# Weight chunks loaded and split two at a time in a two-layer hybrid encoder

## What was changed

Each call for an even chunk now does the work of that chunk and the next, and a call for an odd chunk does nothing. A load brings 1 MB into two adjacent buffers of `raw`, one ScalarE instruction makes two chunks of `w_hi`, and one VectorE instruction two chunks of `w_lo`. The sizes of the rings, TensorE's program and the points where the other engines call `ahead` stay as they are.

```diff
             def load(r, s, view, k0, col):
+                if s % 2:
+                    return
                 if not (isinstance(r, int) and r == 0 and s < RAWS):
-                    sp.wait_ge(lo_ready, r * RING + (s + 1 - RAWS))
-                sp.dma_start(raw[:, s % RAWS, :].rearrange("p (k n) -> p k n", k=2),
-                             view[:, bass.ds(k0, 2), bass.ds(col, W)]).then_inc(landed[s % RAWS], 16)
+                    sp.wait_ge(lo_ready, r * RING + (s + 2 - RAWS))
+                sp.dma_start(raw[:, s % RAWS:s % RAWS + 2, :].rearrange("p c (k n) -> p (c k) n", k=2),
+                             view[:, bass.ds(k0, 4), bass.ds(col, W)]).then_inc(landed[s // 2 % 2], 16)
...
             def hi(r, s):
-                act.wait_ge(landed[s % RAWS], r * (16 * RING // RAWS) + 16 * (s // RAWS + 1))
+                if s % 2:
+                    return
+                act.wait_ge(landed[s // 2 % 2], r * (16 * RING // RAWS) + 16 * (s // RAWS + 1))
                 if not (isinstance(r, int) and r == 0):
-                    act.wait_ge(chunk_used, r * RING + (s + 1 - RING))
-                act.activation(w_hi[:, s, :], raw[:, s % RAWS, :], ACT.Copy).then_inc(hi_ready, 1)
+                    act.wait_ge(chunk_used, r * RING + (s + 2 - RING))
+                act.activation(w_hi[:, s:s + 2, :], raw[:, s % RAWS:s % RAWS + 2, :], ACT.Copy).then_inc(hi_ready, 2)
...
             def lo(r, s):
-                dve.wait_ge(hi_ready, r * RING + (s + 1))
-                dve.tensor_tensor(w_lo[:, s, :], raw[:, s % RAWS, :], w_hi[:, s, :], ALU.subtract).then_inc(lo_ready, 1)
+                if s % 2:
+                    return
+                dve.wait_ge(hi_ready, r * RING + (s + 2))
+                dve.tensor_tensor(w_lo[:, s:s + 2, :], raw[:, s % RAWS:s % RAWS + 2, :], w_hi[:, s:s + 2, :],
+                                  ALU.subtract).then_inc(lo_ready, 2)
```

More of the change, by code:

```diff
@@ L200, in trunk @@
         ident = consts[:, C_IDENT, :]
-        landed = [sem(f"landed{i}") for i in range(RAWS)]
+        landed = [sem(f"landed{i}") for i in range(RAWS // 2)]
         hi_ready, lo_ready, chunk_used = sem("hi_ready"), sem("lo_ready"), sem("chunk_used")
```

## What the kernel has to compute

```python
# layer 0: HGRN2 recurrence (8 heads) beside a spatial-gating MLP
proj = rms_norm(x, mix_norm[0]) @ w_ab_in          # 2048 x 6144
x = x + concat([hgrn2(proj), sgu(proj)]) @ w_ab_out  # 2048 x 2048
x = x + swiglu(rms_norm(x, ffn_norm[0]))           # 2048 x 11264, 5632 x 2048
# layer 1: sliding-window attention, 32 heads, 4 kv heads, sinks and bias
qkv = rms_norm(x, mix_norm[1]) @ w_qkv             # 2048 x 2560
x = x + window_attention(qkv) @ w_c_out            # 2048 x 2048
x = x + swiglu(rms_norm(x, ffn_norm[1]))
out = rms_norm(x, final_norm)
```

## Where the time went without the edit

| what | value |
|---|---|
| median time | 2100.82 us |
| profiled execution: its time, its span | 2101.38 us, 2099.6 us |
| TensorE (PE) busy | 2081.8 us, 99% |
| VectorE (DVE) busy | 1242.8 us, 59% |
| ScalarE (ACT) busy | 990.7 us, 47% |
| weight queue (q1): bytes, share of 16 DMA engines' time | 386.97 MB, 57.4% |
| share of TensorE in the chain that ended last | 97% |

### Its profile

One profiled execution on the slowest core, in us unless ns is written; L12 is line 12 of the kernel. 1 busy time (PEld: TensorE's weight loads), 2 busy tenths in 40 slices (PEclk: granted clock), 3 DMA queues, 4 the chain that ended last, 5 costly groups with the idle time before them and its releaser, 6 DMA issues.

```text
span 2099.6 us, 26580 instructions
## 1 busy us (share of the span) xinstructions
PE 2081.8 (99%) x9578; PEld 1724.5 (82%) x9578; DVE 1242.8 (59%) x1438; ACT 990.7 (47%) x1227; POOL 72.6 (3%) x136
## 2 busy tenths in 40 slices
PE   8999999999999999999999999999999999999998
PEld 6888888888888888888888887888888888888886
DVE  5656777655555655556557477655565655656555
ACT  6745655554444444444445466454443444434443
POOL 0000000100000000000000000100000000000000
PEclk9999999999999999999999999999999999999999
DMA  8755444877666766667655644767666666666662
GB/s 262 229 182 169 161 141 148 257 228 215 201 213 199 226 203 202 210 199 229 203 190 179 193 146 139 227 221 229 211 203 219 201 210 207 206 217 202 204 209 100
DMA packets 215416, 419.33 MB, mean 200 GB/s; under 512 B 15200, under 2 KB 20096, under 8 KB 215232
## 3 DMA queue, kind: packets, MB, share of 16 engines
q1 hardware_dynamic: 202832, 386.97, 57.4%
q0 software_dynamic: 8736, 27.27, 4.6%
q10 hardware_dynamic: 3792, 4.34, 0.8%
HBM read 401.10 MB, written 17.29 MB: 199 GB/s over the span
## 4 chain that ended last, share of the span: by engine, by line
PE 97%; DVE 1%; ACT 1%; DMA 0%; issue 0%; ACTq 0%; SPq 0%
PE ps L1230 93%; PE ps L1337 1%; ACT probs L674 1%; PE ps L1256 0%; PE ps L1537 0%; PE ps L1512 0%; DVE w_lo L746 0%; DMA x<-in_x 0%; DVE probs L1106 0%; PE ps L1373 0%; PE ps L1290 0%; PE ps L1350 0%; PE ps L1310 0%; PE ps L1525 0%; PE ps L1359 0%; PE ps L1297 0%
## 5 line engine op out<-in xcount | busy, mean ns | idle before, releaser
L746 DVE TENSOR_TENSOR w_lo<-raw,w_hi 128x1024 fp32r<-128x1024 f32 x728 | 868.5, 1221 | 534.4 <-ACT w_hi L383 532.8
L383 ACT ACTIVATE w_hi<-raw 128x1024 fp32r<-128x1024 f32 x728 | 758.4, 1059 | 826.4 <-PE ps L1230 593.5
L1230 PE MATMUL ps<-w_hi,xT_hi 128*128 128x512 f32 x1952 | 764.0, 391 | 1.1 <-DVE xT_lo L765 1.1
L1230 PE MATMUL ps<-w_hi,xT_lo 128*128 128x512 f32 x1952 | 761.0, 390 | 0.0
L1230 PE MATMUL ps<-w_lo,xT_hi 128*128 128x512 f32 x1952 | 761.0, 390 | 0.0
L1230 PEld LDWEIGHTS ps<-w_hi,xT_hi 128*128 128x128 f32 x1952 | 367.2, 188 | 77.9 <-DVE xT_lo L765 1.5
L1230 PEld LDWEIGHTS ps<-w_hi,xT_lo 128*128 128x128 f32 x1952 | 367.1, 188 | 76.5
L1230 PEld LDWEIGHTS ps<-w_lo,xT_hi 128*128 128x128 f32 x1952 | 367.3, 188 | 75.3
L1230 PE MATMUL ps<-w_lo,h0T_hi 128*128 128x512 f32 x640 | 252.3, 394 | 0.0
L1230 PE MATMUL ps<-w_hi,h0T_hi 128*128 128x512 f32 x640 | 251.1, 392 | 0.0
L1230 PE MATMUL ps<-w_hi,h0T_lo 128*128 128x512 f32 x640 | 248.6, 388 | 0.0
(11 more groups left out here) (183 smaller groups left out, 1015.2 us busy)
## 6 DMA issues: line engine op xcount, KB each, us to landing
raw<-in_w_ffn_in SPq DMA_DIRECT2D x352, 512.0 KB, 4.5
raw<-in_w_ffn_out SPq DMA_DIRECT2D x176, 512.0 KB, 4.3
raw<-in_w_ab_in SPq DMA_DIRECT2D x96, 512.0 KB, 4.6
raw<-in_w_qkv SPq DMA_DIRECT2D x40, 512.0 KB, 4.4
raw<-in_w_ab_out SPq DMA_DIRECT2D x32, 512.0 KB, 5.0
raw<-in_w_c_out SPq DMA_DIRECT2D x32, 512.0 KB, 4.7
hid_dram<-hid_blk POOLq DMA_DIRECT2D x20, 512.0 KB, 3.3
hid_rows<-hid_dram POOLq DMA_DIRECT2D x80, 128.0 KB, 5.0
```

The source lines that it names most:

```text
L383: act.activation(w_hi[:, s, :], raw[:, s % RAWS, :], ACT.Copy).then_inc(hi_ready, 1)
L746: dve.tensor_tensor(w_lo[:, s, :], raw[:, s % RAWS, :], w_hi[:, s, :], ALU.subtract).then_inc(lo_ready, 1)
L1230: ins = pe.matmul(banks[:, t, :], a[:, k0 + h, ts], w[:, s, h * W:(h + 1) * W], start=first and h == 0 and i == 0, stop=last and h == 1 an ...
```

## Expected

TensorE, busy 99% of the span, was taken to bound the kernel; added latency in the steady stream, start and attention gave 2100.8 + 6.3, about 2107 us, range 2102.5 to 2126 us, with 67% for slower.

## Measured

The edit cost 0.93% of the run time.

The changed kernel takes 2120.67 us, the median of four runs (2118.58 to 2122.86), against 2101.01 us for the kernel before on the same chip: a ratio of 1.0093, with a 95% interval of 1.0079 to 1.0106. It is slower by 0.9%, or 19.7 us. The profiled execution is the fastest of the four, 2118.58 us with a span of 2116.8 us, so its trace shows 17.2 of the 19.7 us, and the rest can't be placed.

What follows compares the result with a forecast made beforehand.

Steps and rivals of the forecast that it cites:

- The saving: ScalarE and VectorE: part of the fixed cost per instruction, and half the load issues, lie beside TensorE's path; worth nothing.
- The steady stream: Weight loads: 1 MB takes about 6.1 us, a buffer pair cycles in some 10.5 us against TensorE's 10.9; fits, barely.
- The start: First product: 512 KB more stands ahead of x and the first lo takes 2.3 us on VectorE; about 2 us later.
- The attention: Between softmax and pT, three lo become four chunks, the first waiting for a hi pair: 1.3-2 us twice, about 3.3.
- 1 us for the stream: Steady stream: the ring of eight chunks should absorb the delays of the dense mixers, so only 1 us is counted.
- A pair cycle over 10.9 us: Both dense mixers: loads would become the limit, at some 2125 us; no separate chance given.
- Slack at the start and in the attention: TensorE's side has slack the chain hides, leaving a microsecond or two, near 2102 us; no separate chance given.

## Afterwards

### Why the prediction was right in its direction and too small

**The main cause.** With the same four raw buffers, the change has two loads under way instead of four, and a pair of buffers is free again only after a landing of 5.0 us, a 1.92 us `hi` and a 2.29 us `lo`, one after the other: 9.4 us. Where TensorE has a full ring ahead of it this is hidden. Where the ring has to be filled, at the start and from an output projection into its mixer, it is not. At the start: between 30 and 60 us the weight queue moved 5.29 MB instead of 6.73, ScalarE began its pass over the gates at 65.30 us instead of 60.21, and TensorE ran dry for 3.9 us. On the way into the mixers the late `lo` stand ahead of the residual sum `x` on VectorE, and TensorE waited 2.8 us for that sum. Together with the attention's coarser steps, 5.4 us, this is all of the loss: with single chunks in the first four rounds, the projections before each dense mixer, the mixers' first two rounds and the attention, and 560 of 728 chunks still in pairs, the kernel took 2101.28 us against 2101.19 for the kernel before.

- *The saving was put at nothing.* Right. VectorE and ScalarE became free by 36 and 62 us, and the end did not move for it, since neither sets the end in the mixers. "VectorE: DVE Perf Modes" of the Trainium skill, section "The TRN2 errata", gives (N + 151)/0.96 ns for an fp32 tensor_tensor add of N elements, by which 1224 and 2291 ns are the estimate for the subtract here. The trace agrees: 1221 and 2289 ns. By the trace a pair saves 2 x 1221 - 2289 ns on VectorE, about 0.15 us.
- *The steady stream was held to fit, barely: 6.1 us for 1 MB and a cycle of 10.5 us, against 10.9 us for four chunks on TensorE.* The conclusion was right for the dense mixers, where the rings are full: 687.54 us for 3024 matmuls before and 687.56 us after. The load was oversized: it lands in 5.0 us, and the cycle was 9.4 us where it was read, near 50 us.
- *The start was put at 2 us, for a first load twice as large and a first `lo` twice as wide.* Right: the first product came at 11.71 us instead of 9.94.
- *The attention was put at 3.3 us, 1.3 to 2 for each of two heads, as three `lo` before `pT` become four and the first waits for a pair.* It was 5.4. The first head lost 1.9 us, as reckoned. The second lost 3.5: besides the four chunks in place of three before `pT`, VectorE now split a pair before it could touch the logits, which began 2.4 us behind TensorE's scores. That point, which ends in the middle of a pair (chunk 4 of the second round of the output projection), was overlooked. With narrow instructions and 1 MB loads the wait for `pT` was 1.0 us, as before the change, so this part belongs to the width of the instructions.
- *The step that failed was to count 1 us for the stream because the ring of eight chunks absorbs delays, and to give the filling of that ring no term.* It was reckoned for a ring that is full. The same 9.4 us cycle, fast enough there, is too slow to fill one: with two pairs under way it brings one every 4.7 us to an engine that uses one every 5.5 (an estimate from 9.4 / 2 and from 687.54 us for 252 chunks), a surplus of only 0.8 us a pair. The first rounds lost 6.7 us beyond the start and the two passages into the mixers 0.8 and 2.4 us, 9.9 us that stood in no term. With the 1.8 us at the first product, 5.4 us in the attention and nothing in the mixers these make up the 17.1 us that the trace shows, against a forecast of 6.3. The profile of before held the hint: from 10 to 70 us the DMA engines moved 257 to 289 GB/s, against 209 and 210 in the mixers.
- *A pair cycle over 10.9 us was named as the way to 2125 us.* Not what happened: the loss is near that size, but the mixers have none of it. That the measured time lies within the stated range is thus in part luck: its upper end stood for a limit in the mixers, and the loss came from elsewhere.
- *Slack at the start and in the attention was named as the way to 2102 us.* There was none: 1.8 and 5.4 us came through to the end.

The loads' size alone does not explain it, nor does the instructions' width. With 1 MB loads and narrow instructions the kernel took 2117.42 us, with 512 KB loads and wide instructions 2130.32 us, and with single loads and single instructions whose buffers merely come free in twos 2103.46 us. The order of the times is that of the turn of a buffer pair near 50 us, 8.6, 9.7 and 7.4 us, with 9.4 us for the change itself. How much is lost does not follow from the turn alone: the trace of 512 KB loads with wide instructions is 11.8 us longer than that of the change, and 7.3 of these lie in longer waits for `x` (6.7 us in place of 2.8) and in mixers that took 1.8 and 1.6 us more behind them, at a lower granted clock. Whether a deeper `raw` ring would have saved the pairs was not tried.

"DMA: Bandwidth & Descriptors" of the Trainium skill, section "Rules for kernel authors", asks for 1 MiB or more per DMA for the most bandwidth. In one respect the trace agrees: the same weights took 54.8% of the DMA engines' time instead of 57.4%. The measurement decides against it here, since the queue moved less in the stretch that mattered. "Perfetto Trace Analysis" of the Trainium skill, section "Optimizing Scalar/DVE Operations", has the other side: "If Scalar/Vector aren't saturated, but are causing bubbles on other engines, breaking up instructions may allow work to be completed sooner." The trace agrees: VectorE is 57% busy, and the 6.4 us of waits in the softmax fell to 1.0 us with narrow instructions.

### What to carry to other kernels

Merging transfers and instructions over the same buffers two at a time halves the number of loads under way and puts the landing and the conversion of twice the data in series. Before doing it, work out the turn of a buffer and compare it not only with the consumer's pace but with the pace at which the rings must be filled, at the start and after every stretch in which another stage held the converting engine. Full rings in the long stage say nothing about the passages between stages, so read the waits there one by one. Here pairs cost nothing where the ring was full, and single chunks were needed where it was filled and at fixed points that end in the middle of a pair.

### What the runs showed of the hardware that was not expected

A short stall cost more than its length. Busy time and granted clock of TensorE in the changed kernel, in stretches around its 3.9 us wait for a `lo` (columns: busy us of PE, PEld, DVE, ACT and POOL with their counts, granted clock, DMA share, GB/s):

```profile
77.00:82.00 5.00, 1.13 (x4) 0.67 (x4) 4.46 (x3) 4.97 (x5) 0.00 (x0) 0.78 0.00 0
82.00:85.00 3.00, 3.00 (x8) 2.32 (x8) 2.29 (x1) 0.34 (x1) 0.00 (x0) 0.50 0.75 225
85.00:88.00 3.00, 3.00 (x11) 2.37 (x11) 0.00 (x0) 1.29 (x1) 0.00 (x0) 0.72 0.95 326
88.00:92.00 4.00, 4.00 (x31) 3.73 (x30) 2.45 (x2) 2.78 (x3) 0.00 (x0) 1.00 0.30 115
```

After the wait the granted clock stood at 0.50, the 1.2 GHz level, and between 88 and 92 us it was back at 1.00. The 24 matmuls behind the wait took 8.11 us, where 24 take 5.47 us elsewhere in the same trace, so 3.9 us of waiting cost 6.5. With single chunks in the first four rounds a wait of 2.74 us for `x` before the second mixer was followed by a granted clock of 0.61 over 6 us: the eight transposes behind it took 1.97 us instead of 0.87 and the mixer's stretch 689.52 us instead of 687.54, another 3.1 us. Not every wait did this: behind the 2.2 us wait for `x` before the changed kernel's second mixer the granted clock was 1.00 (1391 to 1400 us) and the stretch took 687.56 us. That the runs of the slower kernels scatter by 4 us and more, and those of the kernel before by 1 to 3, would fit such stalls, but only one run of each was traced.
